# Mixture of experts: rows without a token left out of the gathers, direct stores, and another layout of wide and first places

### Which function is being tuned?

```python
def hier_moe(h, wr_g, br_g, wr_e, br_e, w_gate, w_up, w_down):
    ...
    p_group = jax.nn.softmax((xf @ wr_g + br_g).astype(jnp.float32), axis=-1)
    p_top, g_sel = lax.top_k(p_group, 1)
    fine = (xf @ wr_e + br_e).astype(jnp.float32).reshape(n_tok, N_GROUPS, EXPERTS_PER_GROUP)
    fine = jnp.take_along_axis(fine, g_sel[:, :, None], axis=1)[:, 0]
    e_val, e_sel = lax.top_k(fine, TOP_E)              # TOP_E = 2
    gate = (p_top * jax.nn.softmax(e_val, axis=-1)).reshape(-1)
    expert_id = (g_sel * EXPERTS_PER_GROUP + e_sel).reshape(-1)
    ...
    def expert_block(args):
        xb, e = args
        return (jax.nn.silu(xb @ w_gate[e]) * (xb @ w_up[e])) @ w_down[e]
    ...
```

### What does the change do?

The places are laid out anew: two are loaded ahead of the table (experts 0 and 16) in place of three, and three narrow places in place of two stand between wide ones. A wide place that no expert with many rows claims is given to the next small experts in the order of the list (`at_narrow` counts places from the spare wide ones on, and such an expert's rows fill the first of the two halves). A row without a token has a row number beyond the table of h, the gather leaves such rows out, and the two gather buffers are zeroed once on GpSimd. The result of a half lies as 64 whole rows of 1024 in place of 128 half rows: VectorE writes it with two instructions, and one transfer stores it where two did. The router chain on VectorE gets some small instructions for this.

```diff
--- before.py
+++ after.py
@@ -1648,13 +1648,15 @@
 TOP_E = 2
 HALF = P // 2
 
-FIRST, WIDE = 3, 5
-NARROW = EXPERTS + (SEQ * TOP_E - EXPERTS) // HALF + 1
+FIRST_EXPERTS, WIDE, APART = (0, 16), 5, 4
+FIRST = len(FIRST_EXPERTS)
+LEAD = WIDE * (APART - 1)
+FIXED = FIRST + WIDE + LEAD
+FURTHER = (EXPERTS + (SEQ * TOP_E - EXPERTS) // HALF + 1 - LEAD) // 2 - 1
+NARROW = LEAD + 2 * FURTHER + 2
 HALVES = FIRST + 2 * WIDE + NARROW
-LEAD = 2 * WIDE + 2
-FIXED = FIRST + WIDE + LEAD
-FURTHER = (NARROW - LEAD) // 2 - 1
 TABLE = FIRST + WIDE + NARROW + 1
+NOWHERE = 16384
 WIDE_OF_ONE, NARROW_OF_ONE = -(-(SEQ - HALF) // P), SEQ // HALF
 BLOCKS = -(-HALVES // 4) * 2
 LAMBDA_INIT = 0.8 - 0.6 * float(np.exp(-0.3 * 1))
@@ -1693,15 +1695,17 @@
     parts["index_e"] = np.broadcast_to(np.arange(EXPERTS, dtype=np.float32), (P, EXPERTS))
     parts["index_e_less"] = np.broadcast_to(np.arange(EXPERTS, dtype=np.float32) - EXPERTS, (P, EXPERTS))
     along = lambda a: np.broadcast_to(np.asarray(a, np.float32), (P, len(a)))
-    own = np.where(np.arange(EXPERTS) < FIRST, HALF, 0)
-    origin = np.where(np.arange(EXPERTS) < FIRST, HALF * np.arange(EXPERTS), 0)
+    own, origin = np.zeros(EXPERTS), np.zeros(EXPERTS)
+    for n, e in enumerate(FIRST_EXPERTS):
+        own[e], origin[e] = HALF, HALF * n
     parts["first_rows"] = along(own)
     parts["origin"] = along(origin)
     parts["wide_gap"] = along(HALF * FIRST - own - origin)
     parts["wide_edge"] = along(HALF + P * np.arange(WIDE_OF_ONE))
     parts["narrow_edge"] = along(HALF * np.arange(NARROW_OF_ONE))
-    parts["index_block"] = along(np.concatenate([np.arange(WIDE), np.arange(NARROW)]))
-    parts["pair_edge"] = along(LEAD // 2 + 1 + np.arange(FURTHER))
+    parts["index_wide"] = along(np.arange(WIDE))
+    parts["index_block"] = along(np.concatenate([np.arange(WIDE) - WIDE, np.arange(NARROW)]))
+    parts["pair_edge"] = along(LEAD + 2 * (1 + np.arange(FURTHER)))
     parts["half_edge"] = along(HALF * np.arange(HALVES + 1))
     parts["index_half"] = along(np.arange(HALF))
     parts["token_number"] = (1 + np.tile(np.arange(TT)[None, :] * P, (1, TOP_E)) + np.arange(P)[:, None]).astype(np.float32)
@@ -2401,14 +2405,16 @@
         self.gmax, self.gsum, self.gidx = [now(TT, 1) for _ in range(3)]
         self.top = [now(TT, 1) for _ in range(2)]
         self.idx = [now(TT, 1) for _ in range(2)]
-        self.rest, self.n_wide, self.wide_end, self.wide, self.gap_wide, self.second, self.gap, self.n_narrow = [now(EXPERTS) for _ in range(8)]
+        self.rest, self.n_wide, self.wide_end, self.wide, self.gap_wide, self.second, self.gap, self.n_narrow, self.at_narrow, self.ends_narrow = [now(EXPERTS) for _ in range(10)]
         self.wide_at, self.narrow_at = [now(EXPERTS + 1) for _ in range(2)]
         self.more_wide, self.more = now(EXPERTS, WIDE_OF_ONE), now(EXPERTS, NARROW_OF_ONE)
         self.row, self.half_of, self.local = [now(N, 1) for _ in range(3)]
         self.ends_at = then(WIDE + NARROW, EXPERTS)
+        self.wide_ends = then(WIDE, EXPERTS)
         self.reached, self.value, self.hot = then(N, HALVES + 1), then(N, HALVES), then(N, HALF)
-        self.token, self.block_exp, self.pair_used = then(HALVES), then(WIDE + NARROW), then(FURTHER)
-        self.half, self.pairs = then(1), then(1)
+        self.empty, self.token = then(HALVES), then(HALVES)
+        self.block_exp, self.wide_exp, self.past_wide, self.pair_used = then(WIDE + NARROW), then(WIDE), then(WIDE), then(FURTHER)
+        self.pairs = then(1)
         self.step = ph.sem("router_step")
         self.gmax_done = ph.sem("gmax_done")
         self.gexp_done = ph.sem("gexp_done")
@@ -2513,7 +2519,9 @@
         link(V.tensor_reduce(self.n_narrow, all3(self.more), AX_X, ALU.add))
         push(V.tensor_tensor(all3(self.base), all3(self.base), all3(self.past), ALU.add))
         link(V.tensor_tensor_scan(self.narrow_at[:, 1:], c2["ones"][:, 0:E], self.n_narrow, 0.0, ALU.mult, ALU.add))
-        link(V.scalar_tensor_tensor(self.gap, self.narrow_at[:, 0:E], float(HALF), self.gap, ALU.mult, ALU.add))
+        link(V.tensor_scalar(self.at_narrow, self.narrow_at[:, 0:E], self.wide_at[:, E:E + 1], float(WIDE), ALU.add, ALU.subtract))
+        link(V.scalar_tensor_tensor(self.at_narrow, self.at_narrow, 0.0, self.at_narrow, ALU.min, ALU.add))
+        link(V.scalar_tensor_tensor(self.gap, self.at_narrow, float(HALF), self.gap, ALU.mult, ALU.add))
         link(V.tensor_tensor(all3(self.later), all3(self.later), rows(self.gap, E), ALU.mult))
         link(V.tensor_tensor(all3(self.base), all3(self.base), all3(self.later), ALU.add))
         link(V.tensor_tensor(all3(self.prod), over(all3(self.base).rearrange("p t e -> p (t e)"), TT * E, TOP_E),
@@ -2530,21 +2538,27 @@
             at = slice(TT * k, TT * (k + 1))
             V.tensor_tensor(self.hot[:, at, :], rows(c2["index_half"], HALF), self.local[:, at, :].to_broadcast([P, TT, HALF]), ALU.is_equal
                             ).then_inc(self.placed, 1)
-        push(V.tensor_tensor(self.ends_at[:, 0:WIDE, :], over(self.wide_at[:, 1:], E, WIDE), each(c2["index_block"][:, 0:WIDE], WIDE, E), ALU.is_le))
+        push(V.tensor_scalar(self.ends_narrow, self.narrow_at[:, 1:], self.wide_at[:, E:E + 1], float(WIDE), ALU.add, ALU.subtract))
+        push(V.tensor_tensor(all3(self.wide_ends), over(self.wide_at[:, 1:], E, WIDE), each(c2["index_wide"], WIDE, E), ALU.is_le))
         dve.wait_ge(self.listed, 1)
-        link(V.tensor_scalar(self.token[0:HALF, :], self.LIST[0:HALF, 0:HALVES], 1.0, 0.0, ALU.subtract, ALU.max))
-        V.tensor_copy(G["slot_token"][0:HALF, :], self.token[0:HALF, :]).then_inc(self.slots_ready, 1)
-        link(V.tensor_tensor(self.ends_at[:, WIDE:, :], over(self.narrow_at[:, 1:], E, NARROW), each(c2["index_block"][:, WIDE:], NARROW, E), ALU.is_le))
-        push(V.tensor_scalar(self.half, self.narrow_at[:, E:E + 1], 0.5, None, ALU.mult))
+        listed, low = self.LIST[0:HALF, 0:HALVES], slice(0, HALF)
+        link(V.tensor_scalar(self.empty[low, :], listed, 0.5, float(NOWHERE), ALU.is_lt, ALU.mult))
+        link(V.scalar_tensor_tensor(self.token[low, :], self.empty[low, :], -1.0, listed, ALU.add, ALU.add))
+        V.tensor_copy(G["slot_token"][low, :], self.token[low, :]).then_inc(self.slots_ready, 1)
+        push(V.tensor_reduce(self.wide_exp, all3(self.wide_ends), AX_X, ALU.add))
+        link(V.tensor_tensor(all3(self.ends_at), over(self.ends_narrow, E, WIDE + NARROW), each(c2["index_block"], WIDE + NARROW, E), ALU.is_le))
+        push(V.tensor_scalar(self.past_wide, self.wide_exp, float(E), -float(E), ALU.is_ge, ALU.mult))
+        push(V.tensor_tensor(self.pair_used, c2["pair_edge"], self.ends_narrow[:, E - 1:E].to_broadcast([P, FURTHER]), ALU.is_lt))
         link(V.tensor_reduce(self.block_exp, all3(self.ends_at), AX_X, ALU.add))
-        push(V.tensor_tensor(self.pair_used, c2["pair_edge"], self.half.to_broadcast([P, FURTHER]), ALU.is_lt))
+        push(V.tensor_reduce(self.pairs, self.pair_used, AX_X, ALU.add))
+        link(V.tensor_tensor(self.past_wide, self.past_wide, self.wide_exp, ALU.add))
+        link(V.tensor_tensor(self.block_exp[:, 0:WIDE], self.block_exp[:, 0:WIDE], self.past_wide, ALU.add))
         link(V.tensor_scalar(self.block_exp, self.block_exp, float(E - 1), None, ALU.min))
-        push(V.tensor_reduce(self.pairs, self.pair_used, AX_X, ALU.add))
-        table = G["block_table"]
-        mixed = table[:, FIRST:FIRST + 3 * WIDE].rearrange("p (i k) -> p i k", k=3)
+        table, lead = G["block_table"], FIRST + APART * WIDE
+        mixed = table[:, FIRST:lead].rearrange("p (i k) -> p i k", k=APART)
         push(V.tensor_copy(mixed[:, :, 0], self.block_exp[:, 0:WIDE]))
-        push(V.tensor_copy(mixed[:, :, 1:3], self.block_exp[:, WIDE:3 * WIDE].rearrange("p (i k) -> p i k", k=2)))
-        link(V.tensor_copy(table[:, FIRST + 3 * WIDE:TABLE - 1], self.block_exp[:, 3 * WIDE:]))
+        push(V.tensor_copy(mixed[:, :, 1:APART], self.block_exp[:, WIDE:WIDE + LEAD].rearrange("p (i k) -> p i k", k=APART - 1)))
+        link(V.tensor_copy(table[:, lead:TABLE - 1], self.block_exp[:, WIDE + LEAD:]))
         V.tensor_copy(table[:, TABLE - 1:TABLE], self.pairs).then_inc(self.table_set, 1)
 
     def gates_on_vector(self, dve):
@@ -2587,8 +2601,8 @@
     def __init__(self, n, j=None):
         self.n, self.j = n, j
         self.parity = n % 2
-        k, place = divmod(n - FIRST, 3)
-        self.wide = FIRST <= n < FIRST + 3 * WIDE and place == 0
+        k, place = divmod(n - FIRST, APART)
+        self.wide = FIRST <= n < FIRST + APART * WIDE and place == 0
         wides = min(max(0, k + (place > 0)), WIDE)
         first = n + wides
         if n < FIRST:
@@ -2679,9 +2693,9 @@
         sg = ph.sb("silu", [HALF, 2, D_EXP])
         hid = ph.sb("hidden", [HALF, 2, D_EXP])
         hT = ph.sb("hidden_turned", [P, 2, D_EXP // P, HALF])
-        y = ph.sb("y", [P, 2, BANK])
+        y = ph.sb("y", [HALF, 2, D])
```

(61 more changed lines are left out.)

### Where does the old version spend its time?

One profiled execution on the slowest core, in us unless ns is written; L12 is line 12 of the kernel. 1 busy time (PEld: TensorE's weight loads), 2 busy tenths in 40 slices (PEclk: granted clock), 3 DMA queues, 4 the chain that ended last, 5 costly groups with the idle time before them and its releaser, 6 DMA issues. The chain is left out here.

```text
span 3152.0 us, 36064 instructions
## 1 busy us (share of the span) xinstructions
PE 2810.8 (89%) x13430; PEld 1853.9 (59%) x13430; DVE 1619.1 (51%) x2277; ACT 679.5 (22%) x1202; POOL 410.1 (13%) x257
## 2 busy tenths in 40 slices
PE   9988999999989999969978999785989969999884
PEld 7777888877777887736763333334766743333331
DVE  5575898565567996576971111114667651111112
ACT  1242111022323110073230000003336220000001
POOL 0010113211101113200000000001324000000000
PEclk9998999999989999989989999988999979999897
DMA  5132765233324663164249999995213279999997
GB/s 186 54 141 82 240 207 167 107 120 99 121 93 148 214 218 108 63 185 127 67 157 374 394 392 393 395 405 181 80 53 124 77 264 385 394 391 393 400 395 297
DMA packets 251498, 685.03 MB, mean 217 GB/s; under 512 B 23600, under 2 KB 140316, under 8 KB 197068
## 3 DMA queue, kind: packets, MB, share of 16 engines
q1 hardware_dynamic: 243436, 656.15, 56.7%
q0 software_dynamic: 7904, 26.74, 2.7%
HBM read 628.78 MB, written 54.05 MB: 217 GB/s over the span
## 5 line engine op out<-in xcount | busy, mean ns | idle before, releaser
L2824 PE MATMUL bank<-expert_w_raw,expert_x_turned 128*64 128x512 f32 x2240 | 552.2, 641 | 99.3 <-DMA expert_w_raw<-in_moe_w_up_dram 49.3
L2824 PEld LDWEIGHTS bank<-expert_w_raw,expert_x_turned 128*64 128x64 f32 x2240 | 168.1, 147 | 420.7 <-issue 383.0
L153 PE MATMUL bank<-first_XH,first_w_high 128*128 128x512 f32 (+1 forms) x944 | 370.2, 392 | 0.1
L154 PE MATMUL bank<-first_XL,first_w_high 128*128 128x512 f32 (+1 forms) x944 | 363.4, 385 | 0.0
L155 PE MATMUL bank<-first_XH,first_w_low 128*128 128x512 f32 (+1 forms) x944 | 363.2, 385 | 0.0
L2916 DVE TENSOR_TENSOR expert_hidden<-expert_silu,bank 64x512 f32<-64x512 f32 x70 | 47.5, 679 | 588.0 <-ACT expert_silu L2892 588.0
L233 DVE TENSOR_TENSOR first_w_low<-first_w_raw,first_w_high 128x2048 fp32r<-128x2048 f32 (+2 forms) x94 | 287.1, 3054 | 3.2
L2850 PE MATMUL bank<-expert_w_raw,expert_hidden_turned 128*64 128x512 f32 x1120 | 253.5, 597 | 0.9 <-ACT expert_hidden_turned L2886 0.9
L2775 POOL DMA_INDIRECT expert_x_rows<-h_rows,slot_token x70 | 65.8, 940 | 1126.5 <-PE bank L2800 852.3
L153 PEld LDWEIGHTS bank<-first_XH,first_w_high 128*128 128x128 f32 x944 | 179.7, 190 | 43.9 <-issue 9.8
L154 PEld LDWEIGHTS bank<-first_XL,first_w_high 128*128 128x128 f32 x944 | 179.8, 191 | 37.1 <-issue 2.9
(11 more groups left out here) (550 smaller groups left out, 4665.9 us busy)
## 6 DMA issues: line engine op xcount, KB each, us to landing
expert_w_raw<-in_moe_w_gate_dram SPq DMA_DIRECT2D x120, 1024.0 KB, 17.9
expert_w_raw<-in_moe_w_up_dram SPq DMA_DIRECT2D x120, 1024.0 KB, 20.1
expert_w_raw<-in_moe_w_down_dram SPq DMA_DIRECT2D x120, 1024.0 KB, 20.5
ffn_mod_w<-in_ada_w_dram SPq DMA_DIRECT2D x48, 1024.0 KB, 4.9
first_w_raw<-in_w_up_dram SPq DMA_DIRECT2D x88, 512.0 KB, 6.3
first_w_raw<-in_w_down_dram SPq DMA_DIRECT2D x22, 1024.0 KB, 4.8
first_w_raw<-in_w_in_dram SPq DMA_DIRECT2D x20, 1024.0 KB, 5.0
y_rows<-expert_y SPq DMA_DIRECT2D x140, 128.0 KB, 16.7
```

What stands on the lines that cost most here:

```text
L153: nc.tensor.matmul(out, rounded(st[0]), rounded(mv[0]), start=start, stop=False)
L154: nc.tensor.matmul(out, rounded(st[0]), rounded(mv[1]), start=False, stop=False)
L2824: last = nc.tensor.matmul(out, xT[:, h.parity, kk, :], weights.view(s.parity, 2 * part + w)[:, k, :], start=(kk == 0), stop=(kk == KD - 1))
```

### How long did it take before?

| | |
|---|---|
| time, median of 3 runs | 3147.11 us (3146.6 to 3148.13) |
| the profiled execution's own time | 3154.01 us |
| its span in the profile | 3152.0 us |
| TensorE busy, share of the span | 2810.8 us, 89% |
| VectorE, ScalarE, GpSimd busy | 1619.1, 679.5, 410.1 us |
| moved by DMA | 685.03 MB, mean 217 GB/s |
| mean granted TensorE clock | 0.944 of full speed |

### What was predicted before the run?

The prediction took both expert stages as bound by DMA transfers. From 3147 us it took 28 (gathers), 2 (stores) and 34 (one pair of places), giving 3083 us; predicted 3085 us, range 3040 to 3122.

### Did it help?

Run time went down by 2.3%.

| | before | after |
|---|---|---|
| time, median | 3146.86 us (3144.26 to 3148.13) | 3072.18 us (3067.66 to 3079.8) |
| ratio, 95% interval | | 0.9766 (0.9746 to 0.9787) |
| first expert stage, first gather to the first gather of the phase behind it | 1652.88 to 2140.74, 487.9 us | 1653.51 to 2118.15, 464.6 us |
| second expert stage | 2567.37 to 3125.03, 557.7 us | 2543.79 to 3043.09, 499.3 us |

What follows compares the result with a forecast made beforehand.

Steps and rivals of the forecast that it cites:

- The bound: Both expert stages are bound by their transfers, DMA share 1.02 in every stretch; bytes and places count, not instructions.
- The gathers: Expert stages: leaving out rows without a token saves 25 us by bytes to 34 us of DMA time; 28 us taken.
- The stores: Expert stages: the same bytes stored in rows twice as long; no row gives their price, 2 us taken off.
- The places: Expert stages: spare wide places, and experts 1 and 2 where empty, take one pair from one layer, 34 us.
- The way to end slower: Expert 16 empty or needing a second place adds a pair: 3181 us, or 3153 us if gathers save; slower 0.07.

### Why was the prediction right in its sum, and where its terms were wrong?

**The main cause.** The kernel became 75 us faster, from 3146.86 to 3072.18 us. Rows without a token, left out of the gathers, are worth 48 us, and one pair of places less in the second layer is worth 30 us; together 78 us. With those rows fetched again the changed kernel took 3119.92 us in place of 3072.18; with experts 0 and 1 loaded first in place of 0 and 16 it took 3102.23 us.

**The bound was right.** The forecast said that transfers bound the expert stages, with the DMA share at 1.02. It held: from 1700 to 1980 us the share was 1.01 after the change as well. TensorE's wait for turned rows in the first stage fell from 14.9 to 2.0 us, and it stayed at 2.0 us when all rows were gathered again, yet that stage was then as long as before (487.8 against 487.9 us).

**The gathers were sized at 28 us and gave 48.** The forecast took for the rows left out a value between two bounds, 25 us by their bytes and 34 us by the gather queue's own time. That step failed, and both bounds with it. Neither holds what the gathered rows did to the other transfers: over the first stage the queue of the plain transfers (weights and stores) was busy 452.6 us with them and 440.9 us without, for the same 177.7 MB. The price per byte was double: 4.46 MB made the first stage 23.1 us longer, and at 395 GB/s they are 11.3 us. It was not that all those rows were row 0: with 64 different rows a half the kernel took 3122.59 us. A row need not be gathered for this: 4.72 MB a stage of plain transfers to partitions 0 to 63 cost even more, 42 us. The same plain transfers to partitions 32 to 95 cost 10 us, about their bytes. So what a plain row costs saturated engines hangs on the partitions that it goes to. The Trainium skill, SBUF — State Buffer, section Door 1: The DMA port swizzle, has partitions 0 to 63 on 8 of 16 ports, and 32 to 95 on all 16; the two runs agree. The gathers fill 0 to 63 too, and in the first stage the packet of a gathered row took 221 ns, near the 228 ns of a plain row to 0 to 63 and far from the 159 ns of one to 32 to 95. That the gathers are dear for the same reason is inferred from this, since their tile was not moved. Why plain rows to 0 to 63 cost 42 us a stage, and gathered ones about 24, stays open; in the first stage the weights' packets took 21 us more beside the first and 12 us more beside the second.

**The stores were sized at 2 us, and none shows.** With two transfers of 2 KB rows for each half the kernel took 3071.01 us, with two of 4 KB rows 3069.19 us, where the changed kernel's one transfer of 4 KB rows took 3072.18 us. Two us are within the spread of its runs (3067.66 to 3079.8 us).

**The places: the number was right, the reason wrong.** One pair in one layer was forecast, at 34 us; it came in the second layer, at 30 us. But the forecast gave it to spare wide places, and to experts 1 and 2 where they are empty, and said itself that no row showed either. With no spare wide place given to small experts the kernel took 3071.54 us, with 116 loads of each weight, as the changed one; with experts 0 and 1 first, and spare places given, it took 3102.23 us and was back at 120. What saved the pair is that expert 16 takes a first place and expert 1 does not. By the packets of the gathers expert 1 has 82 rows in the second layer, far from empty: it takes a wide place with or without a first place, so a first place saves it nothing. Expert 16 has 54 rows, which a first place holds; without one they need a 24th narrow place, and with it comes the rest of a pair. So that one pair came was luck as far as the forecast's reasons go.

**The way to end slower did not come.** The forecast feared that expert 16 would push a layer to a further pair of places, while rows left out still cost the work of a transfer. They do leave packets, but 1088 of them cost about 1 us of the gather queue's time in the first stage, and no layer got a further pair.

The sum of 64 us was near the measured 75 because one pair of places did fall away; the gathers were 20 us too small, the stores 2 us and the places 4 us too large.

### What carries over to other kernels?

Where DMA engines are saturated, price a transfer by the partitions that it reaches as well as by its bytes, and look at whether the GB/s of the stage moves while the share does not: then some transfer costs more than its bytes. A queue's own busy time is no upper bound of what leaving its transfers out will give: here 14 us less of the gather queue made a stage 23 us shorter. Where places are loaded in pairs, count them for the inputs at hand, since one preloaded place on the right expert can save two; where rows left out still leave small packets, the gather queue's packets give these counts.

### What did the hardware show that was not expected?

The same 18 transfers of 64 rows in a stage took 84 us from the kernel when they went to partitions 0 to 63, and 21 us when they went to 32 to 95. Twenty transfers of 57 rows in a stage took 188 us, with the engines' share down to 0.91. Stores out of partitions 0 to 63 showed no such price: a 4 KB packet on the plain queue of the changed kernel, nearly all of them stores, took 162 ns on average from 1700 to 1980 us, where a gathered row took 215 ns. With all rows gathered again, the first stage was as long with stores from 64 partitions (487.8 us) as before with stores from 128 (487.9 us); as other parts of the change differ between these two, the equal lengths alone do not show it.
